# Reordering the prompt's attention units and the loads and norms of the sample in a trunk-layer kernel

### What is the reference?

```python
h = modulate(rmsnorm(x, g_mix_pre), sh1, sc1)            # sh, sc, gt from silu(cond) @ w_mod + b_mod
qa, ka, va, qb, kb, vb = split(h @ w_in)                 # NA heads: 8; heads with sinks: 8 q, 2 kv
# prompt: full attention over its 256 rows, NA heads without, GQA heads with a sink in the softmax
oa = ctx_self_attn(qa, ka, va, None)
ob = ctx_self_attn(qb, kb, vb, sink_b)
# sample: 2-D neighbourhood attention / sliding window with rope, both with cached context keys
x = x + gt1 * rmsnorm(concat(rmsnorm(oa), rmsnorm(ob)) @ w_out, g_mix_post)
x = x + gt2 * rmsnorm(conv_ffn(modulate(rmsnorm(x, g_ffn_pre), sh2, sc2)), g_ffn_post)
# the prompt's ka, va, kb, vb are outputs too (nak, nav, nbk, nbv)
```

### What was edited?

- The prompt's units are taken as: pairs 0 to 3 of the first prompt, pairs 0 to 3 of the second, pairs 4 to 7 of the first, pairs 4 to 7 of the second. The QB projections move from steps 0 to 3 to steps 4 to 7, and ScalarE evicts them instead of VectorE. A prompt group's norm comes one step later.
- The sample's norms, transposes and modulation come one step earlier, its projections start at step 6 instead of 7. The squares of its tiles 0 and 2 (norms 4 and 6) go from VectorE to ScalarE.
- The load of w_qb is issued behind the six tiles xw instead of ahead of them.
- SyncE waits for w_va ("va") before its stores of nak and nav.

```diff
 def unit_of(u):
-    return (u // 8, u % 8, None) if u < NUP else (2,) + UNITS_O[u - NUP]
+    return (u // 4 % 2, u // 8 * 4 + u % 4, None) if u < NUP else (2,) + UNITS_O[u - NUP]
...
                 if n % 4 == 3:
-                    late.append((len(out) + 1, ("gn", n // 4)))
+                    late.append((len(out) + (2 if n < NUP else 1), ("gn", n // 4)))
...
-    more = {k: [("qb", k)] for k in range(4)}
+    more = {4 + k: [("qb", k)] for k in range(4)}
     for j in range(6):
-        for d, x in ((1, ("nq", 4 + j)), (2, ("nr", 4 + j)), (3, ("nx", 4 + j)), (4, ("tp", 4 + j))):
+        for d, x in ((0, ("nq", 4 + j)), (1, ("nr", 4 + j)), (2, ("nx", 4 + j)), (3, ("tp", 4 + j))):
             more.setdefault(j + d, []).insert(0, x)
-    more[6].append(("mod", 1, 0))
-    more[9].append(("mod", 1, 1))
+    more[5].append(("mod", 1, 0))
+    more[8].append(("mod", 1, 1))
...
-        if k >= 7:
-            upto = (k - 6) * len(wp) // (len(pa) - 7)
+        if k >= 6:
+            upto = (k - 5) * len(wp) // (len(pa) - 6)
...
         if k == "qb":
-            ev[st] = "dve"
+            ev[st] = "act"
...
     def on_act(i):
-        return i < 4 or i > 13
+        return i < 4 or i in (4, 6) or i > 13
...
-                if 4 <= u < 8:
+                if 8 <= u < 12:
                     pe.wait_ge(act_ev if EV[("qb", i - 4)] == "act" else dve_ev, ("qb", i - 4))
...
-                pe.wait_ge(dve_attn, ("otn", 2 * (y // 2) + 1 if y < 4 else 4 if k == "woA" else 5))
+                pe.wait_ge(dve_attn, ("otn", 2 + y // 2 if y < 4 else 4 if k == "woA" else 5))
...
-        load_w("qb", di["w_qb"].ap())
         for t in range(6):
             pool.e.dma_start(out=xO[:, t - 2, :] if t in (2, 3) else xws[t if t < 2 else t - 2][:],
                              in_=di["xw"].ap()[t * 128:(t + 1) * 128, :]).then_inc(l_xw[t].h, l_xw[t].tick("in", 16))
+        load_w("qb", di["w_qb"].ap())
...
             if k in ("K", "V"):
                 ts = slice(st[1] * 128, (st[1] + 1) * 128)
                 sp.wait_ge(act_ev if EV[st] == "act" else dve_ev, st)
+                sp.wait_ge(l_w["va"], "all")
```

More of the change, by code:

```diff
@@ L145, in attn @@
                 if n % 4 == 3:
-                    late.append((len(out) + 1, ("gn", n // 4)))
+                    late.append((len(out) + (2 if n < NUP else 1), ("gn", n // 4)))
         st += [x for k, x in late if k == len(out)]
         out.append(st)
-    out.append([x for k, x in late if k == len(out)])
+    while any(k >= len(out) for k, _ in late):
+        out.append([x for k, x in late if k == len(out)])
     return out
@@ L920, in scalar_program @@
                 n = st[1]
-                i = n % 8 if n < NUP else PAIRS_O[n - NUP]
+                i = unit_of(n)[1] if n < NUP else PAIRS_O[n - NUP]
                 if n < NUP:
@@ L1002, in norm_squares @@
             if 6 <= i < 10:
-                dve.wait_ge(dve_norm, ("ssq", i - 2))
+                dve.wait_ge(act_norm if on_act(i - 2) else dve_norm, ("ssq", i - 2))
             dve.e.scalar_tensor_tensor(out=(junk_a if i < 10 and i % 2 == 0 else junk)[0:p, :], in0=rows_, scalar=1.0, in1=rows_, op0=ALU.mult, op1=ALU.mult,
@@ L1170, in vector_program @@
                 for c in range(4):
-                    ci = (g % 2) * 4 + c if g < 4 else (5 - g) * 4 + c
-                    dst = OTnP[:, ci, (g // 2) * 256:(g // 2) * 256 + 256] if g < 4 else OTnO[:, ci, :]
+                    ci = g // 2 * 4 + c if g < 4 else (5 - g) * 4 + c
+                    dst = OTnP[:, ci, (g % 2) * 256:(g % 2) * 256 + 256] if g < 4 else OTnO[:, ci, :]
                     ins = dve.e.scalar_tensor_tensor(out=dst, in0=OT[g % 2][:, c, 0:w], scalar=ggT[:, ci:ci + 1], in1=rg[:, 0:w],
```

### What did one profiled run look like?

One profiled execution on the slowest core, in us unless ns is written; L12 is line 12 of the kernel. 1 busy time (PEld: TensorE's weight loads), 2 busy tenths in 40 slices (PEclk: granted clock), 3 DMA queues, 4 the chain that ended last, 5 costly groups with the idle time before them and its releaser, 6 DMA issues.

```text
span 410.4 us, 7505 instructions; the slowest of 8 cores (406.4 to 410.4 us)
## 1 busy us (share of the span) xinstructions
PE 345.8 (84%) x2700; PEld 191.3 (47%) x2700; DVE 221.1 (54%) x404; ACT 182.1 (44%) x327; POOL 111.4 (27%) x141
## 2 busy tenths in 40 slices
PE   0221697985989898999979989999999999999994
PEld 0221443443546554544545555555555555444442
DVE  0320322396645432578768759877777777233222
ACT  2720012385344524557755775555555555231111
POOL 8120220231205550222130216555443333100000
PEclk9999998995889999999999899999999999999999
DMA  7999999999296399999999995999992000011121
GB/s 216 255 168 155 171 172 206 297 212 175 37 158 119 49 159 209 156 177 173 162 172 164 165 205 89 147 169 170 169 179 59 0 2 0 2 51 52 67 80 60
DMA packets 22116, 55.67 MB, mean 136 GB/s; under 512 B 1824, under 2 KB 3264, under 8 KB 21824
## 3 DMA queue, kind: packets, MB, share of 16 engines
q0 software_dynamic: 16000, 42.07, 63.3%
q1 hardware_dynamic: 5520, 11.03, 8.4%
q10 hardware_dynamic: 560, 2.10, 1.6%
HBM read 88.32 MB, written 5.78 MB: 229 GB/s over the span
## 4 chain that ended last, share of the span: by engine, by line
PE 71%; DMA 11%; DVE 7%; issue 4%; ACT 4%; POOL 1%; another core or an unknown queue 0%; DVEq 0%; ACTq 0%; POOLq 0%
PE pp L690 27%; PE pp L527 14%; PE pp L779 14%; DMA wka<-w_a 11%; PE pp L726 4%; PE pp L682 3%; PE pp L636 2%; PE pp L583 2%; ACT PT L918 2%; PE pp L519 1%; DVE OTnP L1173 1%; PE pp L601 1%; PE pp L653 1%; DVE OT L1153 1%; DVE xn L1012 1%
## 5 line engine op out<-in xcount | busy, mean ns | idle before, releaser
L690 PE MATMUL pp<-h2T,wu 128*128 128x260 bf16 (+1 forms) x704 | 117.2, 329 | 2.7 <-ACT h2T L965 1.9
L690 PEld LDWEIGHTS pp<-h2T,wu 128*128 128x128 bf16 x704 | 68.7, 98 | 49.6 <-issue 4.5
L973 ACT ACTIVATE ta<-pp,cst_s 128x772 f32<-128x772 f32 x44 | 43.3, 991 | 45.5 <-PE pp L690 45.5
L1362 POOL TENSOR_TENSOR aT<-ta,ta 128x772 bf16<-128x772 f32 x22 | 40.1, 1822 | 72.8 <-DVE ta L1243 58.1
L918 ACT ACTIVATE PT<-pp 128x516 bf16<-128x516 f32 (+5 forms) x52 | 41.5, 810 | 37.1 <-PE pp L601 21.5
L779 PE MATMUL pp<-wd,aT 128*128 128x512 bf16 x264 | 57.1, 379 | 0.2 <-POOL aT L1362 0.2
L1240 DVE SCALAR_TENSOR_TENSOR ta<-pp,cst_s,ta 128x771 f32<-128x771 f32 x44 | 44.8, 1019 | 20.0 <-ACT ta L973 19.9
L1243 DVE SCALAR_TENSOR_TENSOR ta<-pp,cst_s,ta 128x771 f32<-128x771 f32 x44 | 44.9, 1021 | 4.6
L779 PEld LDWEIGHTS pp<-wd,aT 128*128 128x128 bf16 x264 | 25.8, 98 | 31.4 <-issue 0.5
L1334 POOL TENSOR_TENSOR sq<-OT 128x256 bf16<-128x256 f32 (+1 forms) x23 | 17.1, 742 | 82.6 <-DVE OT L1153 82.5
L519 PE MATMUL pp<-identb,xn 128*128 128x128 bf16 x128 | 12.2, 252 | 22.1 <-DVE xn L1012 22.1
(11 more groups left out here) (192 smaller groups left out, 466.8 us busy)
## 6 DMA issues: line engine op xcount, KB each, us to landing
wm<-w_mod POOLq DMA_DIRECT2D x11, 1024.0 KB, 24.0
wu<-w_up POOLq DMA_DIRECT2D x22, 512.0 KB, 16.2
wd<-w_down POOLq DMA_DIRECT2D x11, 512.0 KB, 16.3
HB<-nabias POOLq DMA_DIRECT2D x4, 580.5 KB, 20.2
xws<-xw POOLq DMA_DIRECT2D x4, 512.0 KB, 74.8
wo<-w_out POOLq DMA_DIRECT2D x1, 2048.0 KB, 22.6
Gbc<-gscr SPq DMA_DIRECT2D x2, 1024.0 KB, 11.9
y_p<-xP SPq DMA_DIRECT2D x8, 256.0 KB, 2.0
```

The source lines that it names most:

```text
L690: ins = pe.e.matmul(pu[:, lo:hi], lhsT=wu[g % NWU][:, kc, gv, :], rhs=h2T[:, kc, lo:hi], start=(kc == 0), stop=(kc == 7))
L973: act.e.activation(out=ta[g % 2][gv][:], in_=pp[UP_PP[u % 4]][:, 0:NH2], func=AF.Identity, bias=cbT[:, ch:ch + 1], scale=cwT[:, ch, 1:2]). ...
L1362: pool.e.tensor_tensor(out=aT[:, g, :], in0=ta[g % 2][0][:], in1=ta[g % 2][1][:], op=ALU.mult).then_inc(pool_a.h, pool_a.tick(g))
```

### How long did it take before?

| what | value |
|---|---|
| median of 3 runs | 409.38 us (408.97 to 409.43) |
| the profiled execution's own time | 412.0 us |
| its span, slowest core | 410.4 us (cores 406.4 to 410.4) |
| busy: PE / DVE / ACT / POOL | 84% / 54% / 44% / 27% |
| chain that ended last | PE 71%, DMA 11%, DVE 7%, issue 4%, ACT 4% |

### What was predicted before the run?

TensorE's fixed order was taken as the bound, losing time to late operands: 11.4 us filled, less 7.6 of QB and about 1 of low clock, 2.8 us gained. Forecast 406.6 us, range 401.5 to 411.0.

### What happened to the run time?

Slower: a run takes 0.82% more time than it did.

| | before | changed |
|---|---|---|
| median | 409.38 us (408.97 to 411.08, 5 runs) | 413.49 us (412.62 to 413.51, 5 runs) |
| ratio to before, 95% interval | | 1.0082 [1.0055, 1.0109] |
| span by core, profiled execution | 406.4 to 410.4 us | 406.4 to 412.4 us |
| V projection starts, mean of 8 cores | 66.3 us | 64.5 us |
| last QB projection ends | 83.9 us | 101.3 us |

The changed kernel is slower by 0.8%, about 3.4 us by the means of the runs (the ratio) and 4.1 between the medians. V starts 1.8 us earlier on the mean core, the sample's scores 1.0 us later.

The account below looks back on a forecast made before the run.

Parts of the forecast that it names:

- the V projection would no longer wait for w_va: At the V projection: nak stores no longer compete with w_va, so V starts 2 us earlier at full clock, some 3 us in all.
- TensorE would reach the first QB projection near 85 us: At the first QB projection: TensorE arrives at about 85 us, must wait for w_qb, and 7.6 us of work moves behind 90 us.
- the stretch from 92 to 108 us would fill: TensorE before the sample's first scores: 9.7 us lost there, part of the 11.4 us expected to be filled.
- w_qb was expected near 90 us, the last sample tile near 82: Loads behind w_va: sample tiles land earlier by w_qb's about 7.8 us, the last near 82 us; w_qb lands last, near 90.
- the catch: At the first QB projection, about 85 us: TensorE must wait for w_qb, and the 3 us won at V drown there.
- I expect these 11.4 us to be filled, less the 7.6 of QB: TensorE from 92 to 116 us: 11.4 us lost get filled, less 7.6 of QB and about 1 of low clock: 2.8 us gained.
- the 9.7 us said to be lost from 92 to 108 us: TensorE from 92 to 108 us: 6.3 us of full-clock work done in 16 us, so 9.7 lost.
- a wait for the sample's normalized rows alone: TensorE between 92 and 108 us: it waits for the sample's normalized rows, then runs at a granted clock of 0.53 and 0.62.
- Behind 158 us TensorE is nearly always busy, so this arrives at the end: After the sample's first scores, about 158 us: the 2.8 us gained before carry through to the kernel's end.
- The counter-case that was given: w_qb lands near 94 us beside both sets of stores, TensorE is slow for several us after: 411 us; slower overall had 0.25.

### Why was the prediction wrong?

Forecast were 406.6 us, 0.7% faster; measured were 413.49 against 409.38 (medians), a ratio of 1.0082 [1.0055, 1.0109]. The forecast was a sum: the 11.4 us of full-clock time that TensorE lost between 92 and 116 us would be filled, less 7.6 us of QB projections that now lie there and 1 us of low clock, so 2.8 us gained.

**The main cause.** The change takes the four QB projections out of the prompt's first four attention steps and loads w_qb behind the sample's rows. With nothing else changed than putting both back (in a pair of kernels that both load w_mod's last block ahead of two w_up loads), the ratio to the kernel before, each on its own chip, went from 1.0072 [1.0048, 1.0097] to 0.9988 [0.9965, 1.0010], 3.4 us. The QB projections were TensorE's filling in steps that ScalarE and VectorE pace. Without them TensorE loses 10.3 us of full-clock time (length less busy time by granted clock) between 66 and 92 us on the mean core (mean over the eight cores), 5.4 before, and the 7.6 us of QB are still to be done.

**What held.** That the V projection would no longer wait for w_va: on core 0 it began at 65.0 instead of 68.1 us, at full clock. That TensorE would reach the first QB projection near 85 us (83.7) and have its 7.6 us of QB behind it. That the stretch from 92 to 108 us would fill.

**What was off in size.** w_qb was expected near 90 us, the last sample tile near 82; they landed at 83.1 and 73.9 on core 0. By the forecast the loads only changed places: it let V start 2 us earlier and left the loads behind w_va where they were. But w_va itself landed 4.5 us earlier on this core, and the set behind it took 19.7 us instead of 22.0. Holding the stores back sped up the loads: w_va landed 7.0 us behind the weight ahead of it on the mean core, 9.4 before (6.8 to 7.0 in all kernels profiled with the held stores, 9.0 to 9.4 in those without; no kernel held the stores back and changed nothing else). The Trainium skill (DMA: Bandwidth & Descriptors, "Issuing engines are not separate DMA queues") says that transfers started by different engines run on the same 16 DMA engines and interleave. By that rule the stores of nak slow the loads beside them, and the trace agrees with these 2.4 us. So the wait for w_qb that the forecast called the catch was only 0 to 1.3 us in the changed kernel; TensorE came to its first QB projection about when w_qb landed. With the units reordered, QB late and w_qb behind the sample's rows, but the stores not held, w_qb landed at 88.1 us, TensorE waited 5.2 to 6.9 us, and the kernel took 1.0151 of before.

**The step that failed: "I expect these 11.4 us to be filled, less the 7.6 of QB".** It put at nothing what TensorE would lose in the steps that the QB projections left. First, the 9.7 us said to be lost from 92 to 108 us were those of the slowest core in an execution of 412.0 us, 2.6 over the median; the mean core lost 6.9. Second, that stretch did fill, to a loss of 3.6, but the hole did not close, it moved: 4.9 us more were lost from 66 to 92 us. On core 0 TensorE waited 6.5 us there for ScalarE's and VectorE's work, and the granted clock fell to 0.5 (1.2 GHz) from 80.1 us for 6.8 us. Third, an earlier start of the sample's projections is not an earlier end: even with QB early, when they began 8.6 us earlier than before, the way from V to the sample's first scores took 89.8 us (89.2 before), and from 92 to 154 us the mean core lost 13.1 us of full-clock time (13.3 before), now waiting for VectorE's copies, modulation and evictions. A sum of holes in one stretch counted as gain what in-order engines lose a few steps on.

The forecast also read the hole as a wait for the sample's normalized rows alone and hoped for earlier tiles. TensorE's waits from 92 to 108 us in the kernel before, core 0:

```profile
PE pp L519 <- DVE xn L1012: 2.6, 1, 2.6
PE pp L715 <- POOL sq L1334: 2.6, 1, 2.6
```

Half of them were for GpSimd's squares (sq) of a prompt group's norm, which the change puts one step later. And the tiles' early landing was not what the projections lacked: in the changed kernel the last tile landed at 73.8 us and the sample's projections began at 95.0 (mean core); with QB early it landed at 83.8 and they began at 90.3.

**The other step that failed: "Behind 158 us TensorE is nearly always busy, so this arrives at the end".** The load of w_out, with which the unbroken stretch of transfers begins, was issued 19.0 us ahead of the sample's first scores instead of 21.5. The last w_mod block, 66 to 70 us behind it, came 1.2 to 2.4 us too late on three cores, where before it had 1.2 to 3.5 us to spare. That this is not the main cause was shown by loading the block earlier: the wait was gone and the ratio stayed at 1.0072. With the units, the QB projections and w_qb in their old places and the change's other steps kept, five cores waited, and the same move brought 1.0070 [1.0040, 1.0100] to 1.0031 [1.0013, 1.0048]. What was left there was on the slowest cores alone: the mean core took 406.2 us, 406.4 before.

**The counter-case that was given** (w_qb near 94 us, then 411 us) had the right side by a wrong way: w_qb was early, not late.

**Open.** Why the slowest core falls further behind the mean in the kernels with the sample's steps moved (2.6 to 4.0 us, 1.7 to 2.1 before) was not tried. It goes with a fall of the clock to half near 205 us on some cores, which no profile without these steps shows. Nor was it tried how much of the hole between 66 and 92 us is the pace of ScalarE and how much the arrival of w_qb, as both end near 83 us in the changed kernel and the QB projections and their load were only put back together.

### What carries over to other kernels?

Work that an engine does while it would else wait for others is cheap where it stands. Moved behind a later load it leaves a hole and has still to be done; here 3.4 us of its 7.6 were lost, though the load came earlier than forecast. Before a hole is counted as gain, follow what would run next in it and which engine's result that waits for. And take the size of a hole from all cores, or from an execution near the median, not from the slowest core alone. Where a queue of transfers has no pause later, a load that is issued 2.5 us later against its use can run out of the 1 to 3 us that it had to spare.

### What did the runs show of the hardware?

The stores of 1 MB of nak beside the weight loads delayed w_va, a load of 2 MB cast to bf16, by 2.4 us (9.4 and 7.0 us behind the weight ahead of it, mean core). The granted clock of TensorE fell to half (1.2 GHz) for 6.8 us on core 0 of the changed kernel, behind attention steps in which its waits were 1.2, 0.8, 0.4 and 2.1 us and it was busy for 2.9 of the 7.0 us from 73.1 us on. In the changed kernel the half clock also began between 204 and 210 us on six of eight cores (on none before), where the conditioning matmuls of two columns each stand; what decides on which cores was not found.
